# Softmax exponentials on ScalarE issued right behind their scores, ahead of the copies of transposed tiles, in a two-layer transformer kernel

### Which function is being tuned?

```python
scores = jnp.einsum("bcqhd,bckhd->bchqk", qc, k_band).astype(jnp.float32) / math.sqrt(d)
scores = jnp.where(valid, scores + bias[None, None], NEG_INF)
probs = jax.nn.softmax(scores, axis=-1).astype(v.dtype)
out = jnp.einsum("bchqk,bckhd->bcqhd", probs, v_band)
...
p1 = jax.nn.softmax(jnp.where(mask, s1, NEG_INF), axis=-1)
p2 = jax.nn.softmax(jnp.where(mask, s2, NEG_INF), axis=-1)
w = (p1 - lam * p2).astype(vt.dtype)
return jnp.einsum("bhqk,bhkd->bhqd", w, vt)
```

### What was edited?

"exp" is taken out of the list. ScalarE makes each exponential when it comes to the item "score" u, j. It still waits for the same pair of maxima. Since "score" stands ahead of "turn" in a step, the exponentials of tile i are now issued ahead of the copies of tile i - 2. The orders of the other engines stay as they were, and so do the instructions.

```diff
@@ heads
             if 2 <= i <= 5:
                 do("turn", u, 2 * i - 4)
                 do("turn", u, 2 * i - 3)
-            if i < 4:
-                do("exp", u, i)
             yield
@@ scalar_engine
-                elif what == "exp":
-                    u, t = i
-                    w.wait_ge(SG["neg"], at("exp", u, t))
-                    for j in (2 * t, 2 * t + 1):
-                        p = F(p_home(u, j))[:, 0:128 * (t + 1)]
-                        act(p, p, ACT.Exp, bias=soft(u, "nm", j), accum_out=soft(u, "su", j)).then_inc(SG["exped"], 1)
+                elif what == "score":
+                    u, j = i
+                    n = 128 * (j // 2 + 1)
+                    w.wait_ge(SG["neg"], (at("score", u, j) + 1) // 2)
+                    p = F(p_home(u, j))[:, 0:n]
+                    act(p, p, ACT.Exp, bias=soft(u, "nm", j), accum_out=soft(u, "su", j)).then_inc(SG["exped"], 1)
```

### Where does the old version spend its time?

One profiled execution on the slowest core, in us unless ns is written; L12 is line 12 of the kernel. 1 busy time (PEld: TensorE's weight loads), 2 busy tenths in 40 slices (PEclk: granted clock), 3 DMA queues, 4 the chain that ended last, 5 costly groups with the idle time before them and its releaser, 6 DMA issues.

```text
span 1589.9 us, 18569 instructions
## 1 busy us (share of the span) xinstructions
PE 1505.0 (95%) x7194; PEld 1195.8 (75%) x7194; DVE 843.7 (53%) x1441; ACT 617.9 (39%) x1117; POOL 178.7 (11%) x121
## 2 busy tenths in 40 slices
PE   7999999999899999999889879998999999999996
PEld 6776677778688888888667678666677888888885
DVE  3544455545653444444757866335534665565454
ACT  3543355523441323223437512216433443333233
POOL 0011100012000000001223260000001111121012
PEclk9999999999899999999899979899999999999998
DMA  6232122222133222322322101001123233223221
GB/s 233 80 99 79 54 67 66 80 78 95 53 106 106 92 95 93 106 93 93 112 93 67 40 1 34 14 27 50 58 92 106 84 101 120 93 93 106 90 70 53
DMA packets 39687, 130.22 MB, mean 82 GB/s; under 512 B 4656, under 2 KB 5040, under 8 KB 39600
## 3 DMA queue, kind: packets, MB, share of 16 engines
q1 hardware_dynamic: 39600, 129.03, 25.0%
HBM read 124.82 MB, written 4.19 MB: 81 GB/s over the span
## 4 chain that ended last, share of the span: by engine, by line
PE 80%; DVE 9%; ACT 6%; issue 3%; DMA 1%; POOL 1%; DVEq 0%; SPq 0%; ACTq 0%; POOLq 0%
PE bank L1029 78%; ACT Fm L1340 4%; DVE Fm L1669 3%; PE bank L1032 3%; ACT Whi L1340 2%; DVE Fm L1661 2%; DVE Fm L1760 1%; DVE Wlo L1661 1%; POOL Fm L2216 1%; DMA Wraw<-in_w_in_dram 0%; DVE sm L1665 0%; ACT L1340 0%; DMA Fm<-in_relb_dram 0%; DVE Fm L1665 0%; ACT Xr L1340 0%
## 5 line engine op out<-in xcount | busy, mean ns | idle before, releaser
L1029 PE MATMUL bank<-Rm,Whi 128*128 128x512 f32 x2816 | 879.1, 394 | 0.0
L1029 PEld LDWEIGHTS bank<-Rm,Whi 128*128 128x128 f32 x2816 | 535.7, 190 | 110.5 <-issue 0.7
L1029 PE MATMUL bank<-Rm,Wlo 128*128 128x512 f32 x1408 | 567.4, 403 | 24.9 <-ACT Rm L1340 7.5
L1661 DVE TENSOR_TENSOR Wlo<-Wraw,Whi 128x1024 fp32r<-128x1024 f32 (+1 forms) x211 | 258.6, 1228 | 185.9 <-ACT Whi L1340 185.7
L1029 PEld LDWEIGHTS bank<-Rm,Wlo 128*128 128x128 f32 x1408 | 268.1, 190 | 92.7 <-issue 36.4
L1340 ACT ACTIVATE Whi<-Wraw 128x1024 fp32r<-128x1024 f32 (+1 forms) x224 | 232.8, 1043 | 217.2 <-PE bank L1029 208.6
L2216 POOL TENSOR_TENSOR Fm<-Fm 128x512 f32<-128x512 f32 x94 | 142.0, 1520 | 904.6 <-ACT Fm L1340 364.0
L1029 PE MATMUL bank<-Xr,Whi 128*128 128x512 f32 x736 | 226.6, 389 | 0.0
L1340 ACT ACTIVATE Fm<-bank 128x512 f32<-128x512 f32 (+4 forms) x243 | 103.4, 456 | 225.9 <-PE bank L1029 155.4
L1029 PEld LDWEIGHTS bank<-Xr,Whi 128*128 128x128 f32 x736 | 138.2, 188 | 28.6
L1029 PE MATMUL bank<-Xr,Wlo 128*128 128x512 f32 x368 | 143.2, 389 | 0.0
(11 more groups left out here) (90 smaller groups left out, 800.0 us busy)
## 6 DMA issues: line engine op xcount, KB each, us to landing
Wraw<-in_w_in_dram SPq DMA_DIRECT2D x68, 512.0 KB, 3.5
Wraw<-in_w_ff_dram SPq DMA_DIRECT2D x64, 512.0 KB, 3.5
Wraw<-in_w_up_dram SPq DMA_DIRECT2D x44, 512.0 KB, 3.5
Wraw<-in_w_o_dram SPq DMA_DIRECT2D x16, 512.0 KB, 3.5
Wraw<-in_w_down_dram SPq DMA_DIRECT2D x16, 512.0 KB, 3.5
Wraw<-in_w_ab_dram SPq DMA_DIRECT2D x8, 512.0 KB, 3.5
Wraw<-in_w_down_end_dram SPq DMA_DIRECT2D x8, 384.0 KB, 3.1
Fm<-in_x_dram SPq DMA_DIRECT2D x8, 256.0 KB, 7.0
```

What stands on the lines that cost most here:

```text
L1029: return e.matmul(o, l, r, start=first, stop=last)
L1661: return e.tensor_tensor(o, x, y, op)
```

### What were the times without the change?

| what | value |
|---|---|
| median of 3 runs | 1594.1 us (1591.85 to 1594.42) |
| the profiled execution | 1591.85 us, span 1589.9 us |
| TensorE busy (PE) | 1505.0 us, 95% |
| VectorE (DVE), ScalarE (ACT), GpSimd (POOL) busy | 843.7 us (53%), 617.9 us (39%), 178.7 us (11%) |
| chain of work that ended last | PE 80%, DVE 9%, ACT 6%, issue 3%, DMA 1%, POOL 1% |
| granted TensorE clock, mean | 0.972 of full speed |

### What did the forecast say?

TensorE's uninterrupted run of panel matmuls (busy 95%) was taken as the bound. Stalls of 36.9 us plus 11 us of clock made 48 us, so 1640 for the profiled execution, 1642 on the median; range 1616 to 1662.

### Faster or slower?

The kernel now needs 2.8% more time.

| | before | after |
|---|---|---|
| median, same chip | 1594.26 us (4 runs) | 1638.83 us (4 runs, 1635.3 to 1645.0) |
| ratio | | 1.028, 95% interval 1.0245 to 1.032 |
| the profiled execution | 1591.85 us | 1639.96 us, span 1638.0 us |
| granted TensorE clock, mean | 0.972 | 0.961 |

The changed kernel takes 44.6 us more by the medians, 48.1 us by the spans of the profiled executions. First the page: busy time of each engine.

A forecast was written before the change was run, and what follows sets the result against it.

The forecast's parts named there:

- stalls and clock: Chosen case, whole kernel: late copies stall TensorE 36.9 us and its clock falls cost 11 us more; 1642 us, chance 0.52.
- Gain 0: At the 24 reordered places exponentials start no earlier, since they wait for VectorE's maxima (unit 0: a table load): gain 0.
- V1: TensorE's product with the copies of t=1, issued in step 4; forecast +2.53 us in units 1 and 2, +4.35 in 4 to 7.
- V0: TensorE's product with the copies of t=0, issued in step 3; forecast +3.90 us in unit 9, +1.90 in unit 10.
- The stalls: TensorE's added waits for late ScalarE copies, summed over units 0 to 11: 36.9 us, none of it coming back later.
- Unit 9's term: In unit 9, V0 goes from 1078.18 to 1082.08 and V1 from 1083.22 to 1088.2; counted as +4.9 us.
- The clock: Of 12 new TensorE stalls of 1.9 us or more, two thirds bring a clock fall: 8 x 1.4 = 11 us.
- The strict order of ScalarE: ScalarE never takes a ready copy past a waiting exponential; the sum stands by that rule, and would otherwise be zero.
- no change: Rival: TensorE reaches V0 and V1 late enough everywhere that the reordering does not bite; 1594 us, chance 0.04.
- faster: Rival: exponentials and VectorE's normalisation start earlier by the copies' time, at most 11.5 us; 1583 us, chance 0.03.
- Partly absorbed: Rival: TensorE's lateness runs into waits ending on something not late, leaving 5 to 22 us; 1599 to 1616, chance 0.10.
- Stalls without the clock: Rival: the 12 new stalls bring no clock fall, leaving only 37 us of waits; 1631 us, chance 0.24.

The follow-up runs named there:

- the run of step 3: Kernel before with the exponentials ahead of the copies only in step 3 of each unit (tile t=3): 1635.26 us, ratio 1.026.
- the filled kernel: Changed kernel plus 3 to 14 small matmuls (fillers) issued by TensorE ahead of each product that waits for a late copy: 1628.77 us, ratio 1.022 against the kernel before.
- the run with `u < 8`: Kernel before with the change in units 0 to 7 only, units 8 to 11 keeping the old order: 1621.86 us, ratio 1.018.
- the wait alone: Kernel before, but ScalarE waits for the maxima where the changed kernel does, then makes copies, then exponentials: 1613.09 us, ratio 1.0125.
- The second measurement of the changed kernel: The changed kernel, unaltered, run once more for a second trace against the kernel before: 1629.38 us against 1592.18, ratio 1.0226.
- 153.5 with the fillers: Kernel before plus 7 small matmuls ahead of the scan's first product and 6 ahead of unit 9's first transpose of the values: 1586.91 us, ratio 0.9961.

### Why was the prediction right, and where its steps were off?

Forecast were 1642 us and a range of 1616 to 1662; measured 1638.83. The case was "stalls and clock".

- **Gain 0**: right. The exponentials wait for the maxima at every place still.
- **Which products wait**: right for V1 in units 1 to 10 and for V0 in 9 to 11. It failed for V0 in units 4 to 7: forecast nothing, measured 0.18 us in unit 4 and 1.03 in each of the others.
- **The stalls**: forecast 36.9 us. Measured, as new waits in the timeline less those that were there before: units 0 to 3 -0.3, 2.8, 2.8, 1.5 (0.45, 2.98, 2.98, 1.71 forecast); unit 4 3.0 and units 5 to 7 3.3 each (3.86); unit 8 2.0 (2.1); unit 9 4.3 (4.9); unit 10 3.35 (4.2); unit 11 1.2 (2.2). Together 30.5 us. Unit 0's term can't be read: that wait is 0.4 to 1.5 us in traces of either order. In units 5 to 7 V1 waits 2.79 us and not 4.35. It is 1.1 us less than with V0 on time (3.91, in the run of step 3), as TensorE was already late at V0; but even the two waits together, 3.82, are 0.5 below the forecast. From unit 9 on three things were left out or too large. 0.37 us are given back behind V1 of unit 9, and 0.6 in unit 11 at a wait for VectorE (2.60 before, 2.02 now). I passed too much of V0's lateness on to the last exponentials: in the filled kernel, at full clock, V1 of unit 9 starts 5.67 us behind V0, 0.63 more than before, where 1.1 more was forecast. And behind V0 of units 9 and 10 the clock fell, and TensorE's slower work filled a part of V1's wait, so the stalls and the clock, which the forecast adds, overlap. (Unit 9's term is also a slip: 1088.2 less 1083.22 is 5.0.)
- **The clock**: forecast 11 us for 8 falls of 1.4 us among 12 new stalls. In the first stage, where 6 of them lie, 2 were followed by a fall, 1.5 us each. The rest of the term can be bounded, not read: what the span has over the new waits is 48.1 - 30.5 = 17.6 us in the profiled execution, of which 6.65 lie in the stretch that isn't touched, and 37.9 - 29.0 = 8.9 us in the other, whose new waits are 29.0. So the term was at most 9 to 11 us, of which the fillers took back 5 to 7; the rest stays open. The sum of stalls and clock was 38 to 41.5, where 48 was forecast. The total of the profiled execution came near the forecast by luck, through the 6.65 us outside. The step that failed is the size of the stalls, by 6.4 us. The falls were also fewer than forecast in the first stage (2 of 6, not two thirds), and how many follow is not fixed by the waits: 2 in both executions of the changed kernel, 4 in the run with `u < 8`, none with the fillers.
- **The strict order of ScalarE**: the wait alone cost 20.9 us and held up copies that were ready. The rule of the Trainium skill that the forecast named ("TensorE: Matmul & The Clock Gate", section "Architectural detail: the array is 16× 32×32, not 1× 128×128") agrees with that row.
- **The rivals**: "no change" and "faster" are refuted by every part of the change run alone. "Partly absorbed" is refuted for what lies behind the attention, which was only shifted, and holds in small within units 4 to 7. "Stalls without the clock" (1631) is nearly as good as the case chosen. The second measurement of the changed kernel (37.2 us over) lies at 1631 on the first median.

### What carries over to other kernels?

On an engine that works in order, an instruction that waits costs its place to all that is ready behind it: put the ready copies ahead of the wait, and price a reorder by who waits for the copies, as reader or for their bank. A lateness early in a unit shortens the next wait, so late products in one unit are not simply added. Where TensorE must wait for 2 us anyway, small products in that wait can keep its clock up. They are free only as long as they are shorter than the wait; where there is none they cost their full time.

### What did the hardware show unasked?

**The granted clock differs between executions of one kernel.** In the first stage, instruction for instruction the changed kernel, the kernel with `u < 8` came out at 348.69 and not 345.00 (26.9 us late, not 23.3), 0.7 us of it from unit 0's wait:

```profile
348.69 0.47 PE L1033 MATMUL bank<-Rm,Wlo 128*128 128x512 f32 x1 [2.87 <-ACT Fm L1344]
```

Its windows show falls where the changed kernel had none, two on the way and one behind the 2.87 us before 348.69:

```profile
152.00:156.00 4.00, 4.00 (x14) 3.40 (x14) 0.77 (x1) 2.42 (x4) 0.00 (x0) 0.57 0.00 0
260.00:264.00 4.00, 2.27 (x9) 2.17 (x10) 1.56 (x5) 2.05 (x6) 0.00 (x0) 0.66 0.00 0
348.00:352.00 4.00, 3.31 (x11) 2.62 (x12) 1.65 (x2) 1.50 (x2) 0.00 (x0) 0.76 0.04 7
```

In the changed kernel the same place read 1.00:

```profile
345.00:349.00 4.00, 4.00 (x18) 3.33 (x19) 1.54 (x2) 0.81 (x1) 0.00 (x0) 1.00 0.22 53
```

Over 22 executions of the kernel before, the mean clock goes from 0.973 to 0.966 and the time from 1589.1 to 1600.1 us, the slowest with the lowest clock. So its scatter is for the most part clock. Two measurements of the changed kernel, each with an interval of about 0.3% either way, differ by 0.6%. The Trainium skill, same page, section "What's actually happening", says of a kernel's start that the number of matmuls at the low clock differs from run to run; these rows show it in the middle of one.

**A fall can outlast its stall by far.** Behind the 2.18 us wait at the scan the clock stayed at half for some 17 us, while TensorE was counted busy 4.00 of every 4 us with 12 to 15 instructions. Keeping it up there and behind the wait in unit 9 was worth 6 to 7 us, more than the 3.9 us of the two waits. By the traces, the stretch from the scan's first product to the place at 1150.46 took 161.8 us before and 153.5 with the fillers (993.82 to 1147.27).
